# Attention outputs for two key heads at once, sample softmax among the prompt steps, and a first stage that goes by token tiles

### Which function is being tuned?

```python
def rms_norm(x, g):
    y = x * lax.rsqrt(jnp.mean(x * x, axis=-1, keepdims=True) + EPS)
    return y * g

def sgu_mixer(h, w_in, ...):             # layer 0; h = rms_norm(x, g)
    z = jax.nn.gelu(h @ w_in)
    u, v = jnp.split(z, 2, axis=-1)
    v = layer_norm(v, ln_g, ln_b)
    mixed = einsum('gts,bnsgc->bntgc', tril(w_s), v) + b_s
    return (u * mixed) @ w_out

def sink_attention(q, k, v, q_pos, k_pos, sinks):   # layer 1; window 128, HEAD_DIM 64
    logits = jnp.einsum('bnqkgd,bnskd->bnkgqs', q, k) * HEAD_DIM ** -0.5
    rel = q_pos[:, :, None] - k_pos[:, None, :]
    logits = jnp.where((rel >= 0) & (rel < WINDOW) & (k_pos >= 0), logits, -jnp.inf)
    m = jnp.maximum(jnp.max(logits, axis=-1, keepdims=True), sink)
    p = jnp.exp(logits - m)
    denom = jnp.sum(p, axis=-1, keepdims=True) + jnp.exp(sink - m)
    return jnp.einsum('bnkgqs,bnskd->bnqkgd', p / denom, v)
# prompt: keys of the block of 128 and of the block before it; sample: 128 cached keys + 8 new ones
```

### What was edited?

Stage 1: `x` is loaded by token tile, with the first weights ahead of seven of the nine tiles; the norm gain is multiplied in before the transposes; each token tile is turned, split and multiplied with the first block of `v` weights while the next ones are loaded and normalised; the spatial weights are prepared after that block. Attention: keys of two neighbouring blocks are adjacent (`kT` has four slots, one copied), so one 256-wide matmul gives the scores of both; the outputs of two key heads go side by side to the two column halves of TensorE, with 512-wide moving probabilities; half of the mask goes to GpSimd. The sample's scores, exponentials and scaling run in three rounds at steps 25, 27 and 29, its outputs take 20 wider matmuls with the values stationary and no transpose behind them, and the prompt outputs are split in three token ranges. The rows of `attn_w_o` are loaded in the order that this gives. The core of the diff:

```diff
+        def x_unit(t, h):
+            n = 128 if t < 8 else 64
+            src = ps[:, 5 + (2 * t + h) % 3, :].rearrange("p (k n) -> p k n", k=4)[:, :, 0:n]
+            return n, src, hh[:, 4 * h:4 * h + 4, 128 * t:128 * t + n], hl[:, 4 * h:4 * h + 4, 128 * t:128 * t + n]
...
+        def round_at(c):
+            r = (c - ROUND_STEP) // 2
+            return r if (c - ROUND_STEP) % 2 == 0 and 0 <= r < len(ROUNDS) else None
...
             def wo_pair(c, p, m=0, i=None):
                 for s in range(2):
-                    load(sp, attn_w_o[0, :, bass.ds(at(256 * c + 128 * s, 256 * m, i), 128)], s, 8, p, m, i)
+                    src = attn_w_o[0, :, bass.ds(at(256 * c + 128 * s, 256 * m, i), 128)].rearrange(
+                        "(a f h p) n -> f a p h n", a=2, f=2, h=4)
+                    sp.wait_ge(w_lo, at(2 * p + s - 1, 2 * m, i))
+                    for f in range(2):
+                        for a in range(2):
+                            sp.dma_start(wraw[64 * f:64 * f + 64, s, 512 * a:512 * a + 512].rearrange("p (h n) -> p h n", h=4),
+                                         src[f, a]).then_inc(w_in[s], 16)
             wo_pair(0, P_WO)
...
             sp.dma_start(kc[:, :, :], cache_swa_k[0].rearrange("b w h d -> w b (h d)")).then_inc(kc_in, 16)
-            sp.dma_start(vc[:, :, :], cache_swa_v[0].rearrange("b w h d -> w b (h d)")).then_inc(kv_in, 16)
-            for b in range(NB):
-                sp.dma_start(vn[:, b, :], qkv[64 + NT * b:64 + NT * b + NT, 8, 1280:1536]).then_inc(vn_in, 16)
+            sp.wait_ge(w_lo, 2 * P_WO + 2)
+            sp.dma_start(vc, cache_swa_v[0].rearrange("b w h d -> w b (h d)")).then_inc(kv_in, 16)
...
+            sp.wait_ge(z_pv, 1)
             with sp.Fori(0, 3) as i:
                 wo_pair(1, P_WO + 1, 1, i)
...
+            def mask(c):
+                pool.wait_ge(p_cp, c + 1)
+                if c >= 8:
+                    pool.wait_ge(o_full, c // 2 - 1)
+                pool.tensor_tensor(pc[:, c % 4, 0:256].rearrange("p (h n) -> p h n", h=2),
+                                   pt[:, c % 4, 0:256].rearrange("p (h n) -> p h n", h=2),
+                                   tb2[:, C_CURT:C_CURT + 128].unsqueeze(1).to_broadcast([128, 2, 128]), mult).then_inc(p_mskp, 1)
+            def sample_probs(r):
+                b0, b1 = ROUNDS[r]
+                n = b1 - b0
+                pool.wait_ge(z_rc, r + 1)
+                old, fresh = zp[:, b0:b1, 0:128], zp[:, b0:b1, 0:NT]
+                pool.tensor_tensor(old, old, z_small(Z_DEN + b0, n).unsqueeze(2).to_broadcast([128, n, 128]), mult).then_inc(z_nrm, 1)
+                pool.wait_ge(z_nrm, 3 * r + 1)
+                pool.tensor_tensor(zpn[:, b0:b1, :], fresh, tb2[:, C_NEW:C_NEW + NT].unsqueeze(1).to_broadcast([128, n, NT]),
+                                   mult).then_inc(z_nrm, 1)
+                pool.wait_ge(z_nrm, 3 * r + 2)
+                pool.tensor_tensor(fresh, fresh, zpn[:, b0:b1, :], sub).then_inc(z_nrm, 1)
             for c in range(GROUPS_A):
                 normalise(c)
+                if c >= 6:
+                    mask(c - 2)
+                if round_at(c - 2) is not None:
+                    sample_probs(round_at(c - 2))
+            mask(GROUPS_A - 2)
...
+            def sample_exps(r):
+                act.wait_ge(z_nm, r + 1)
+                n, sc = round_scores(r)
+                for a in range(n):
+                    b = ROUNDS[r][0] + a
+                    ins = act.activation(zp[:, b, :], sc[:, a, 0:129], ACT.Exp, bias=z_small(Z_NM + b, 1),
+                                         accum_out=z_small(Z_DEN + b, 1))
+                ins.then_inc(z_exp, 1)
+            def take_sample(a):
+                act.wait_ge(z_pt, a + 1)
+                act.activation(zpT[:, 4 * a:4 * a + 4, :].rearrange("p b n -> p (b n)"), ps[:, (0, 3)[a], :], ACT.Copy).then_inc(z_cp, 1)
...
-                act.wait_ge(o_ok, PAIRS_A - 1 + k // 4)
-                act.activation(hh[:, k, 0:SEQ].rearrange("p (t n) -> p t n", n=128), qkv[:, 0:8, 128 * k:128 * k + 128],
-                               ACT.Copy).then_inc(h_hi, 1)
-            act.wait_ge(z_f, 1)
-            act.activation(hh[:, :, SEQ:T].rearrange("p k (b t) -> p k b t", t=NT),
-                           ps[:, 5, :].rearrange("p (b k t) -> p k b t", k=KT, t=NT), ACT.Copy).then_inc(z_h, 1)
+            take_sample(1)
+            for a in range(3):
+                act.wait_ge(o_ok, (6, 12, 16)[a])
+                act.activation(prompt_part(hh, a), prompt_out(a), ACT.Copy).then_inc(o_hi, 1)
+            act.wait_ge(z_pv, 1)
+            for f in range(2):
+                for gp in range(2):
+                    ins = act.activation(sample_part(hh, f, gp), sample_out(f, gp), ACT.Copy)
+            ins.then_inc(z_h, 1)
+            act.sem_inc(h_hi, KT)
...
             def mask(c):
                 dve.wait_ge(p_cp, c + 1)
-                if c >= 6:
-                    dve.wait_ge(o_full, c - 1)
-                dve.copy_predicated(pc[:, c % 2, :].rearrange("p (h n) -> p h n", h=4),
-                                    tb2[:, C_CURT:C_CURT + 128].bitcast(i32).unsqueeze(1).to_broadcast([128, 4, 128]),
-                                    pt[:, c % 3, :].rearrange("p (h n) -> p h n", h=4)).then_inc(p_msk, 1)
+                if c >= 8:
+                    dve.wait_ge(o_full, c // 2 - 1)
+                dve.copy_predicated(pc[:, c % 4, 256:512].rearrange("p (h n) -> p h n", h=2),
+                                    tb2[:, C_CURT:C_CURT + 128].bitcast(i32).unsqueeze(1).to_broadcast([128, 2, 128]),
+                                    pt[:, c % 4, 256:512].rearrange("p (h n) -> p h n", h=2)).then_inc(p_msk, 1)
...
+            def sample_blocks():
+                dve.wait_ge(z_new, 1)
+                same = tb2[64:128, C_BLK:C_BLK + 64].rearrange("p (b t) -> p b t", t=NT)[:, :, 0]
+                dve.tensor_tensor(zblk, ps[64:128, 0, 0:128].unsqueeze(1).to_broadcast([64, NB, 128]),
+                                  same.unsqueeze(2).to_broadcast([64, NB, 128]), mult).then_inc(z_blk, 1)
+            def low_part(a):
+                dve.wait_ge(o_hi, a + 1)
+                dve.tensor_tensor(prompt_part(hl, a), prompt_out(a), prompt_part(hh, a).bitcast(f32), sub).then_inc(o_lo, 1)
...
             take_o(PAIRS_A - 2)
+            sample_blocks()
             take_o(PAIRS_A - 1)
-            sample_rest()
-            for k in range(2, KT):
-                low_part(k)
+            low_part(0)
+            low_part(1)
+            low_part(2)
+            sample_low()
+            dve.sem_inc(h_lo, KT)
...
                     pe.wait_ge(qk_c, 3 * n + 3)
                 if c >= 2:
                     pe.wait_ge(p_exp, c - 1)
-                for old in range(2 if n else 1):
-                    for j in range(2):
-                        for e in range(2):
-                            col = 256 * j + 128 * (1 - old)
-                            ins = pe.matmul(ps[:, S_BANK[c % 2][e], col:col + 128], qT[64 * e:64 * e + 64, 2 * g + j, :],
-                                            kT[64 * e:64 * e + 64, (n - old) % 3, (g - e) % NKV, :], start=True, stop=True)
+                slot = key_slot(n)
+                for j in range(2):
+                    for e in range(2):
+                        q = qT[64 * e:64 * e + 64, 2 * g + j, :]
+                        o = ps[:, S_BANK[c % 2][e], 256 * j:256 * j + 256].rearrange("p (o n) -> p o n", o=2)
+                        if n:
+                            keys = kT[64 * e:64 * e + 64, slot - 1:slot + 1, (g - e) % NKV, :]
+                            ins = pe.matmul(o, q, keys, start=True, stop=True)
+                        else:
+                            ins = pe.matmul(o[:, 1], q, kT[64 * e:64 * e + 64, 0, (g - e) % NKV, :], start=True, stop=True)
                 ins.then_inc(s_full, 1)
...
-            def output(c):
-                n, g = c // 4, c % 4
-                pe.wait_ge(p_cp, c + 1)
+            def output(p):
+                n, gp = p // 2, p % 2
+                pe.wait_ge(p_cp, 2 * p + 2)
                 if n:
-                    pe.wait_ge(p_msk, c - 3)
+                    pe.wait_ge(p_msk, 2 * p - 2)
+                    pe.wait_ge(p_mskp, 2 * p - 2)
                     pe.wait_ge(v_diff, 4)
-                if c >= 4 and c % 2 == 0:
-                    pe.wait_ge(o_ok, c // 2 - 1)
-                for e in range(2):
-                    o = ps[64 * e:64 * e + 64, 1 + c // 2 % 2, 256 * (c % 2):256 * (c % 2) + 256]
-                    ins = pe.matmul(o, qkv[:, max(n - 1, 0), 1280 + HD * g:1280 + HD * g + HD], pt[:, c % 3, 256 * e:256 * e + 256],
+                if p >= 2:
+                    pe.wait_ge(o_ok, p - 1)
+                for f in range(2):
+                    o, g = ps[64 * f:64 * f + 64, 1 + p % 2, :], 2 * gp + f
```

(198 more changed lines are left out.)

313 lines of the change are left out of this document (125 added, 188 removed).

### Where does the old version spend its time?

The page is one execution under the profiler, slowest core; times in us unless marked ns, Lnnn a source line. Parts: engine busy times, 40 slices in busy tenths (PEclk is TensorE's granted clock), DMA queues, the critical chain, the costliest instruction groups (busy, mean ns, idle before and its releaser), DMA issues.

```text
span 2730.1 us, 42708 instructions
## 1 busy us (share of the span) xinstructions
PE 2648.6 (97%) x17293; PEld 2594.2 (95%) x17293; DVE 1511.9 (55%) x2269; ACT 741.2 (27%) x1132; POOL 118.4 (4%) x91
## 2 busy tenths in 40 slices
PE   6999999999999999999999899999999999999998
PEld 5999999899899999999999898779899999999998
DVE  3223888410466555555557576742655666566546
ACT  4323222311322222222223335731321222222221
POOL 0000000011000000000002101412000000000000
PEclk7999999999999999999999899979999999999999
DMA  3111112112111111111111113001111111111112
GB/s 114 46 39 44 52 48 64 48 56 63 40 48 41 45 47 47 41 45 47 47 41 39 49 41 98 2 9 47 39 41 47 47 44 42 47 47 43 43 48 74
DMA packets 192099, 130.48 MB, mean 48 GB/s; under 512 B 6116, under 2 KB 179068, under 8 KB 191996
## 3 DMA queue, kind: packets, MB, share of 16 engines
q1 hardware_dynamic: 181160, 123.69, 15.1%
q10 hardware_dynamic: 10868, 5.79, 0.7%
HBM read 123.21 MB, written 8.15 MB: 48 GB/s over the span
## 4 chain that ended last, share of the span: by engine, by line
PE 95%; DVE 2%; ACT 1%; issue 1%; SPq 0%; DMA 0%; POOL 0%; DVEq 0%; ACTq 0%; POOLq 0%
PE ps L332 72%; PE ps L1719 14%; PE ps L323 2%; PE ps L817 1%; PE ps L1750 1%; PE ps L826 1%; PE ps L839 1%; DVE hl L1473 1%; PE ps L1775 1%; PE ps L842 0%; PE ps L916 0%; PE ps L917 0%; DVE x L1572 0%; ACT hh L1226 0%; PE ps L1681 0%
## 5 line engine op out<-in xcount | busy, mean ns | idle before, releaser
L332 PE MATMUL ps<-hh,wh 128*128 128x384 f32 (+1 forms) x2616 | 854.1, 326 | 3.7 <-ACT rbc L1244 2.8
L332 PE MATMUL ps<-hh,wl 128*128 128x384 f32 (+1 forms) x2616 | 853.1, 326 | 0.0
L332 PE MATMUL ps<-hl,wh 128*128 128x384 f32 (+1 forms) x2616 | 852.6, 326 | 0.0
L302 ACT ACTIVATE wh<-wraw 128x1024 fp32r<-128x1024 f32 x200 | 212.4, 1062 | 1169.8 <-PE ps L332 1008.1
L332 PEld LDWEIGHTS ps<-hh,wh 128*128 128x128 f32 x2616 | 491.1, 188 | 4.9 <-ACT rbc L1244 3.8
L332 PEld LDWEIGHTS ps<-hl,wh 128*128 128x128 f32 x2616 | 491.0, 188 | 0.0
L332 PEld LDWEIGHTS ps<-hh,wl 128*128 128x128 f32 x2616 | 491.0, 188 | 0.0
L306 DVE TENSOR_TENSOR wl<-wraw,wh 128x1024 fp32r<-128x1024 f32 x200 | 246.7, 1234 | 326.1 <-ACT wh L302 322.5
L1498 DVE TENSOR_TENSOR a_sb<-ps,rbc 128x768 f32<-128x768 f32 x88 | 84.3, 958 | 465.5 <-PE ps L332 464.8
L332 PE MATMUL ps<-fh,wh 128*128 128x384 f32 (+1 forms) x1008 | 330.2, 328 | 5.3 <-DVE wl L306 5.3
L332 PE MATMUL ps<-fh,wl 128*128 128x384 f32 (+1 forms) x1008 | 330.6, 328 | 0.0
(11 more groups left out here) (219 smaller groups left out, 2994.3 us busy)
## 6 DMA issues: line engine op xcount, KB each, us to landing
wraw<-in_ffn_w_up SPq DMA_DIRECT2D x88, 512.0 KB, 3.9
wraw<-in_ffn_w_down SPq DMA_DIRECT2D x44, 512.0 KB, 3.4
wraw<-in_sgu_w_in SPq DMA_DIRECT2D x32, 512.0 KB, 4.3
wraw<-in_sgu_w_out SPq DMA_DIRECT2D x16, 512.0 KB, 3.8
wraw<-in_attn_w_qkv SPq DMA_DIRECT2D x12, 512.0 KB, 3.5
xin<-in_x_prompt SPq DMA_DIRECT2D x4, 1024.0 KB, 8.2
xm<-in_x_prompt SPq DMA_DIRECT2D x8, 512.0 KB, 3.7
wraw<-in_attn_w_o SPq DMA_DIRECT2D x8, 512.0 KB, 3.7
```

Of the source, the lines that this page charges most:

```text
L302: act.activation(wh[:, s, :], wraw[:, s, :], ACT.Copy).then_inc(w_hi, 1)
L332: ins = pe.matmul(ps[:, BANK[area] + c, 0:cn], w[:, s, col:col + 128], mov[part][:, k, c0:c0 + cn], start=start and i == 0 and n == 0, sto ...
```

### How long did it take before?

| | before |
|---|---|
| device time, median of 3 | 2729.19 us |
| the profiled execution: time, span | 2731.93 us, 2730.1 us |
| TensorE busy over the span | 2648.6 us (97%) |
| VectorE, ScalarE, GpSimd busy | 1511.9, 741.2, 118.4 us |
| share of TensorE in the chain that ended last | 95% |
| mean granted clock of TensorE | 0.981 |
| GpSimd, normalising the probabilities of one group (L437, 128 x 512) | 1.337 us x32 |
| VectorE, mask of one group (L665, 128 x 512) | 0.706 us x28 |
| VectorE, one feature tile of prompt outputs into `hl` (L727, 128 x 1024) | 1.217 us x8 |
| ScalarE, the same into `hh` (L548, 128 x 1024) | 1.093 us x8 |
| ScalarE, one exponential of 128 x 129 (L494), reading its sum | 0.374, 0.213 us x128 |

### What did the forecast say?

TensorE was taken to bound the kernel nearly everywhere; savings of 22 us (first stage), 8 (attention steps) and 19 (tail) sum to 49, so 2680 us, between 2666 and 2702 in 8 of 10 cases.

### What happened to the run time?

Run time went down by 1.3%.

The changed kernel takes 2694.86 us (median of 4 executions, 2691.91 to 2697.04) against 2729.24 us of the kernel before (four executions; the 2729.19 us above are the median of three of them). The ratio is 0.9872, with a 95% interval from 0.9855 to 0.9889: 34 us less, where 49 were forecast. The profiled execution took 2691.91 us with a span of 2690.1 us, and its mean granted clock rose from 0.981 to 0.992. It is the fastest of its four executions, and that of the kernel before (2731.93 us) the slowest of its own, so the two traces differ by 40 us and the medians by 34.

What follows compares the result with a forecast made beforehand.

Steps and rivals of the forecast that it cites:

- First stage: Start to end of stage 1: products start near 14 us, TensorE slowest per tile, second v block near 56: 22 us less.
- The forecast end of 56 us: Stage 1: nine tiles about 36 us from near 14, plus 3 for slow clock and 2 for spatial transposes.
- Sample outputs: Tail after the last prompt output: wide matmuls of some 8 us save 20, clock 2 more, less about 3: 19 us.
- The 3 us charged for moving the sample's exponentials among the last steps: Last attention steps: the sample exponentials add about 3 us, taken off the tail's saving.
- Attention steps: 32 steps with TensorE back to back at about 3.3 us: 0.25 us saved per step, 8 us in all.
- Wider score matmuls: Scores in the attention steps, 1.09 us a step: wider matmuls should save up to 0.24 us.
- Fully paired outputs: Outputs in the attention steps, 1.02 us a step: all at the 0.43 pace, saving 0.16 us.
- some is lost to waits: Attention steps: part of the saving goes to waits for GpSimd, whose work grows from 1.34 to about 2.0 us per step.
- The way to a slower kernel that was named: Attention: GpSimd's mask sets 5 us a step, 54 us more, kernel 2742 us; slower by over 0.2% given 0.03.

### Why was the prediction right in direction and range, and where a term failed?

The forecast was 2680 us (2666 to 2702); the changed kernel takes 2694.86 us, 34 us less than before, where 49 were forecast. The range held and the direction was right. Of its three terms, two came out larger than forecast, by 8.5 us together in the profiled executions, and the third had the wrong sign, 19 us off. The range of 36 us was wide, and the first two errors made up for part of the third: that the sum stayed in it is partly luck.

**Main cause of the gain.** Two stretches in which TensorE had waited or run below full clock became short: the first stage, and the sample outputs behind the last attention step, with the projection tile that follows. In the profiled executions they are worth 26 and 23.5 us. With the new first stage alone the kernel took 2706.64 us, 23.2 us less than before. The gain of the sample part was read from the traces and not tried by itself; with the new first stage alone the sample outputs still took 27.8 us, as before.

**First stage, forecast 22 us, measured 26 in the trace and 23 as a run of its own: right in mechanism, a little low.** The mechanism was as put: products start once two token tiles and the first weights are in (forecast near 14 us, measured 13.6), and TensorE is then the slowest engine per tile. The forecast end of 56 us was late: the second v block starts at 49.9 us, or 51.9 with the 2 us of spatial matmuls that now come after it. A tile takes 3.76 us rather than 4.0 (24 products at 0.12 us and eight transposes in 0.88 us, not 1.2), and the slow start cost about 2 us, not 3: the first twelve products took 2.90 us instead of 1.44. The forecast's own terms, 14 + 36 + 3 + 2, also make 55 and not 56. Before, the granted clock had been 0.58 for 27.5 us between the copies.

**Sample outputs, forecast 19 us net, measured 23.5: right in mechanism, low in size.** The stretch between the last prompt output and the projection fell from 27.9 us at a granted clock of 0.58 to 7.4 us at 1.00, where 8 were forecast, and the first projection tile from 14.0 to 11.0 us, 3 us less where 2 had been counted. The new outputs are 20 matmuls, seen as 40 instructions; before there were 64, seen as 128. The 3 us charged for moving the sample's exponentials among the last steps did not appear: counted from one normalisation of an odd group to the next, the turns of two steps in which they run are as long (7.5 us) as those without them. Every engine had idle time within the turn, and no transposes of queries or keys are left there; that this is the reason was not tried.

**Attention steps, forecast 8 us less, measured 11.1 us more: the step that failed.** It had two parts, of which the second is the larger.

- The saving on TensorE was mis-sized. Wider score matmuls were to save 0.24 us a step and saved nothing: 8 instructions of 256 columns take 1.09 us, as 16 of 128 columns did. Fully paired outputs were to save 0.16 us and saved 0.05. The rows on which the forecast rests hold no price for a wider score matmul. In both kernels the score matmuls run two at a time on the row halves (their records start 7 ns apart), and here their time went by columns, not by instructions. With the ring below opened, the stretch took 108.5 us against 111.7 before: 3.2 us less, where 8 were forecast. The Trainium skill, "TensorE: Matmul & The Clock Gate", section "Why this matters for your kernels", says that matmuls with less than 128 rows run side by side when they lie in different row groups; the old and the new code both had that, and the trace agrees, with the 7 ns.
- The allowance "some is lost to waits" hid a ring: a chain of operations in which the last holds up the next round of the first. The forecast compared each engine's work for a step with 3.3 us, but did not follow the order within the queues. The change put the output pair (1.94 us) behind the transposes of the probabilities. So scores, merge of the scores and copy of the outputs on VectorE, reciprocal, normalisation on GpSimd, transposes and outputs came to follow one another, 7.46 us for two steps, while TensorE has 6.4 us of work in them.

The runs show this ring. With the output pair moved ahead of the transposes, and one step later, the kernel took 2679.22 us, 15.6 us less than the 2694.86 of the change as it was made; two steps took 6.38 us and the attention stretch 108.5 us instead of 122.8. So of the 19 us by which this term missed, 14 are the ring and 5 the saving that was mis-sized. With only the copy of the outputs moved behind the next reciprocal on VectorE it took 2687.06 us, 7.8 us less, and two steps took 6.95 us.

**The way to a slower kernel that was named, GpSimd's mask as the pace, is not what happened, but the wait was there.** In the change the output pair waits for the end of that mask, and so starts 0.19 us behind the transposes in the turns of the middle. With the whole mask back on VectorE that wait was gone and the normalisation on GpSimd took 1.43 us instead of 1.13, so two steps took 7.49 us instead of 7.46; the kernel took 2691.13 us, 3.7 us less, and where these lie is open. The chain of waits had pointed to GpSimd, with normalisation and mask by turns and gaps called issue. In its first turns it shows the ring; from 1688.5 us on it had lost the thread at GpSimd's queue, and the timeline of all engines shows what the gaps were.

### What carries over to other kernels?

When no engine is full, count the ring, not the engines: start at one operation, follow what each queue has ahead of the next, and add up until the same operation comes again. An operation joins the ring by its place in an in-order queue, even if nothing later needs its data: here 1.94 us of matmuls and 0.6 us of copying did, and each left it when it was moved past a neighbour. Before counting on wider or paired matmuls, look whether the present ones are already paired and paid by column; and look for the large gains where TensorE stands at a low granted clock between copies.

### What did the runs show of the hardware?

- A normalisation on GpSimd (128 x 512 float32, two operands in SBUF) is slower beside a longer mask of VectorE from SBUF to SBUF: 1.330 us on average with a 512-wide mask on VectorE (0.75 us), 1.113 us with a 256-wide one (0.44 us), where GpSimd did the other half. These are the groups by form of the run with the whole mask on VectorE, and then of the changed kernel:

```profile
L483 POOL TENSOR_TENSOR pr<-pr,den 128x512 f32<-128x512 f32 x32 | 42.6, 1330 | 237.1 <-DVE den L720 237.1
```

```profile
L483 POOL TENSOR_TENSOR pr<-pr,den 128x512 f32<-128x512 f32 x32 | 35.6, 1113 | 225.2 <-DVE den L724 224.1
```

  The Trainium skill, "GPSIMD Engine Reference", section "Specifications", says that GpSimd shares its SBUF interfaces with VectorE and that instructions of VectorE with two SBUF inputs contend with it. The trace agrees, by 0.22 us for 0.31 us more of masking. The mask on GpSimd itself takes 0.73 us for 256 columns, against 0.44 us on VectorE; with the copy of the outputs moved behind the reciprocal the two masks came to overlap, and took 0.81 and 0.66 us.
- The end of the new first stage moves with two things, not one. Its first weights took 7.83 to 9.97 us from issue to landing in the five profiled executions that have it. And its products start 0.21 us apart and go over to 0.12 us at 16.3 to 20.0 us; the trace holds no granted clock before that moment, and 1.00 from it on (the windows print 1.00 for both), so that the slower pace is the lower clock is inferred. In the run with the whole mask on VectorE the weights landed 0.03 us later than in the changed kernel, and the second v block still began 1.07 us later, at 50.98 us, since the second twelve products took 2.56 us instead of 1.54:

```profile
3.08 8.12 DMA wraw<-in_sgu_w_in
...
17.39 2.56 PE ps L1800 x12
```

- Code that no edit touched varies too. From the second v block to the first scores these five executions took 1598.0 to 1602.8 us; TensorE's granted clock stood at 0.50 for 20.5 us in all of that part in the shortest and for 34.1 us in the longest. The changed kernel's times spread over 5.1 us in four executions, those of the kernel before over 2.4 us in seven. How much of the spread of the times without a trace this accounts for was not measured.
